# Round 1 of the experts through the loop of pairs, its first gate matrices in halves

## The chip, the cores and the metric

One NeuronCore of a Trainium2 chip runs the whole program in one launch. The metric is the device time of one execution in microseconds (us). TensorE is the matrix engine (PE in the profile), VectorE is DVE, ScalarE is ACT, GpSimd is POOL, and SyncE (SP) issues nearly all loads. All weights are read from HBM in 32 bits.

## What is computed

256 tokens of width 1024 pass through two layers with attention (one with latent projections, one with blocks of keys), then through a third layer that mixes linear attention with grouped attention, and then through a layer of 64 experts; a norm ends it. The change touches the experts alone. In the reference:

```python
g_idx = argmax(xt @ w_group + b_group)              # one of 8 groups
top_val, top_idx = top_k(e_logits of that group, 2) # two of its 8 experts
gate = g_w * softmax(top_val)
def run_block(xb, e):                               # D_MODEL 1024, D_EXPERT 512
    h = silu(xb @ w_gate[e]) * (xb @ w_up[e])
    return h @ w_down[e]
y = sum over a token's two experts of gate * run_block
```

## The kernel before

**Rounds.** The dense layers run first. The 64 experts follow in 16 rounds of 4 (ROUNDS, GROUP), numbered from 0. Every expert gets 32 slots for tokens (SLOTS); a loop for more tokens stands at the end and is skipped when no expert has more. Each round picks its tokens by a product with a one-hot matrix, computes gate and up, the SiLU (ScalarE) and the product with up (VectorE), turns the result, computes the down product, and adds the round's output to four PSUM banks by a closing sum (`sum_round`, L2917).

**Two kinds of round.** Rounds 0, 1 and 15 take one expert after another (`expert_round`, `expert`; gate and up L2824, down L2841). Rounds 2 to 14 take two pairs each (`paired_round`): the contraction axis of both experts of a pair shares the 128 partitions, 64 each, so that a partition holds 16 rows of a gate matrix, 32 KB in one piece (`pair_gate_up`, L2943), and the down matrices of both stand together (`down_of_pair`, L2853). These 13 rounds are a hardware loop (`Fori`) on every engine. At its top tokens are picked by L2929; a small product, L2956, stands before each gate/up.

**Loads.** Each expert has three matrices of 2 MB: gate, up and down. All are issued by SP, in program order, into one queue. Before each issue SP waits until the buffer is free: `hidden_taken(n)` until TensorE has finished the gate/up products of n experts, `down_taken(n)` the same for down. The buffers are `ring` (six slots of 2 MB, which held the dense layers' weights), `spare` and `extra` (4 MB each, over what attention used; the three names `spare`, `extra` (over the tile `qk`) and `second_set` are one stretch of memory), `early_down` (2 MB) and `late_down` (four pieces of 512 KB). Pairs use `first_set` (ring slots 0 to 3) and `second_set` in turn for gate and up, and one buffer for down, `down_pair` (ring slots 4 and 5).

**Round 0.** `load_first_experts` interleaves the first twelve matrices with the end of the dense layers. Gate/up and down of the four experts: expert 0 ring 0 and 1, ring 2; expert 1 extra, ring 5; expert 2 ring 3 and 4, `early_down`; expert 3 spare, `late_down`.

**Round 1 and the passage to pairs.** Behind these, SP loads gate and up of expert 4 into ring 0 and 1 in quarters of 512 KB, 4 KB per partition. The first three wait for `first_part_used`, which TensorE raises after every second chunk of expert 0's gate/up, the last for its end. A piece of `late_down` stands between them. Then come down 5 (after `down_taken(1)`), gate/up 6, down 4, gate/up 5, down 6, gate/up 7 and down 7 (after `down_taken(5)`), each into a buffer that one expert of round 0 or 1 has left. The pairs 8-9 and 10-11 follow by `load_pair`, the down matrices of 10-11 after `down_taken(10)`, and the rest by `load_further_pairs` in a loop. In that loop the gate and up of a pair wait for the pair before the last, and its down matrices for the down product of the pair just before.

Of the kernel before, what the change touches and what calls it, by code (L numbers as in the profile page):

```python
# [30 lines left out]
KD = D // P  # L31
# [168 lines left out]
def build(nc, t):  # L200

    where, const_cols = const_layout()
    with ExitStack() as ctx:
# [250 lines left out]
        second_gate_up_landed = [sem(f"second_gate_up_landed{i}") for i in range(GROUP)]  # L454
        second_down_landed = [sem(f"second_down_landed{i}") for i in range(GROUP)]
# [156 lines left out]
        def _(sp):  # L612
# [70 lines left out]

            def load_pair(e, q, frees):

                for name, k, free in (("w_gate_2", 0, frees[0]), ("w_up_2", 1, frees[1])):
                    free()
                    src = t[name][0, bass.ds(e, 2)].rearrange("e (p c) f -> (e p) (c f)", c=2 * KD)
                    sp.dma_start(weight_sets[q][:, k, :], src).then_inc(gate_up_landed[q], 16)
                frees[2]()  # L690
                for parity in range(2):
                    src = t["w_down_2"][0, bass.ds(e + parity, 1)].rearrange("e (f k) n -> f (e k n)", k=2 * 4)
                    sp.dma_start(down_pair[parity::2, :], src).then_inc(down_landed[parity], 16)  # L693
# [56 lines left out]
            def load_first_experts():  # L750
# [7 lines left out]
                gate_or_up("w_up_2", 3, spare[:, 1, :], first_gate_up_landed[3])  # L758
                sp.wait_ge(gla_intra, 2)
                down(2, early_down[:], first_down_landed[2])  # L760
                gate_or_up("w_up_2", 1, extra[:, 1, :], first_gate_up_landed[1])
                sp.wait_ge(scores_in_psum, UNIT0["g"] + UNITS_G)
                gate_or_up("w_gate_2", 1, extra[:, 0, :], first_gate_up_landed[1])
                sp.wait_ge(gla_gated, 2)
                sp.wait_ge(out_in_psum, OUT0["g"] + TILES)
                gate_or_up("w_gate_2", 3, spare[:, 0, :], first_gate_up_landed[3])
                projected("w_out_2", 0)
                down(1, ring[:, 5, :], first_down_landed[1])
                gate_or_up("w_gate_2", 2, ring[:, 3, :], first_gate_up_landed[2])
# [3 lines left out]
                gate_or_up("w_up_2", 2, ring[:, 4, :], first_gate_up_landed[2])  # L773
# [16 lines left out]
            down(5, ring[:, 2, :], second_down_landed[1])  # L790
            hidden_taken(2)()
            for k, name in enumerate(("w_gate_2", "w_up_2")):
                gate_or_up(name, 6, extra[:, k, :], second_gate_up_landed[2])
            down_taken(2)()
            down(4, ring[:, 5, :], second_down_landed[0])
            hidden_taken(3)()
            for k, name in enumerate(("w_gate_2", "w_up_2")):
                gate_or_up(name, 5, ring[:, 3 + k, :], second_gate_up_landed[1])
            down_taken(3)()
            down(6, early_down[:], second_down_landed[2])  # L800
            hidden_taken(4)()
            for k, name in enumerate(("w_gate_2", "w_up_2")):
                gate_or_up(name, 7, spare[:, k, :], second_gate_up_landed[3])
            down_taken(5)()
            down(7, ring[:, 5, :], second_down_landed[3])

            def fifth_used():

                hidden_taken(6)()
                down_taken(6)()  # L810
# [96 lines left out]
        def _(act):  # L907
# [440 lines left out]
        def _(dve):  # L1348
# [888 lines left out]
        def _(pe):  # L2237
# [625 lines left out]
            def gate_up_of(n, i):  # L2863

                if n == 0:
                    return (ring[:, 0:2, :], extra, ring[:, 3:5, :], spare)[i]
                if n == 1 and i >= 2:
                    return (extra, spare)[i - 2]
                if n == 1:
                    return ring[:, 3 * (i % 2):3 * (i % 2) + 2, :]  # L2870
                return ring[:, 2 * (i % 2):2 * (i % 2) + 2, :]

            def down_of(n, i):

                if n == 0:
                    return (ring[:, 2, :], ring[:, 5, :], early_down, late_down)[i]
                if n == 1:
                    return (ring[:, 5, :], ring[:, 2, :], early_down, ring[:, 5, :])[i]
                return ring[:, 4 + i % 2, :]

            def expert(n, i, fixed=None, unsignalled=0):
# [6 lines left out]
                elif fixed == 1:  # L2888
                    pe.wait_ge(second_gate_up_landed[i], 32 if i else 128)
# [175 lines left out]
```

## Time and profile before

| what | us |
|---|---|
| median of 3 runs (1324.2 to 1325.58) | 1325.14 |
| profiled execution | 1324.78 |
| its span | 1322.9 |
| TensorE busy, share of the span | 1054.4, 80% |
| VectorE busy | 440.9, 33% |
| ScalarE busy | 271.5, 21% |
| read from HBM over the span | 462.15 MB, 350 GB/s |

The profile shows one execution. Its page cuts the span into 40 slices of 33 us; from slice 14 to slice 39 the DMA engines move 408 to 436 GB/s. A chain of waits followed back from the last instruction names what ended last at each step. "issue" marks time in which an engine waited for nothing that the profile shows. The time from issue to landing of a load includes its time in the queue. A profile of TensorE counts a matmul of the program as two, each with a load of weights.

### The profile page before, as it was taken

To read this page: it belongs to the slowest core of one execution; us is meant where nothing else is said; L and a number is where in the kernel's file an instruction comes from. 1 tells how busy PE (TensorE), PEld (TensorE's weight loads), DVE (VectorE), ACT (ScalarE), POOL (GpSimd) and SP (SyncE) were. 2 spreads that over 40 slices of the span, in tenths; PEclk is the share of its full clock that TensorE was granted. 3 is DMA by queue.
4 is the path that set the end of the run, shared out by engine and by line. 5 is a ranking of instruction groups with operands and counts; after the bars stand their busy time and mean duration, and the time that the engine had idled before them with its cause. 6 is when DMAs were issued, how large, how long until landed. Compare 5 with 4: busy or idle time off the path is not lost.

```text
span 1322.9 us, 28883 instructions
## 1 busy us (share of the span) xinstructions
PE 1054.4 (80%) x12988; PEld 685.3 (52%) x12988; DVE 440.9 (33%) x928; ACT 271.5 (21%) x574; POOL 41.9 (3%) x38
## 2 busy tenths in 40 slices
PE   9999999999999865777485768658686866868685
PEld 6998778888877433343242434334342423434242
DVE  4798776688876211010110101111010101101021
ACT  5655353747562100000000000000000000000001
POOL 0000201002120000000000000000000000000000
PEclk9999999999999988898898988889797979879798
DMA  8572455325397999999999999999999999999996
GB/s 319 170 251 74 160 191 191 100 99 198 120 381 308 415 433 429 408 431 432 436 430 432 436 432 431 433 435 429 434 435 431 431 435 433 430 433 435 426 419 282
DMA packets 52842, 463.93 MB, mean 351 GB/s; under 512 B 6268, under 2 KB 15286, under 8 KB 38071
## 3 DMA queue, kind: packets, MB, share of 16 engines
q1 hardware_dynamic: 52000, 460.81, 83.9%
q10 hardware_dynamic: 790, 2.40, 0.5%
q8 instruction: 37, 0.61, 0.2%
q14 instruction: 15, 0.11, 0.0%
HBM read 462.15 MB, written 1.05 MB: 350 GB/s over the span
## 4 chain that ended last, share of the span: by engine, by line
PE 47%; DMA 41%; DVE 6%; SPq 2%; issue 2%; ACT 1%; POOL 0%; POOLq 0%; DVEq 0%; ACTq 0%
DMA second_set<-in_w_up 37%; PE bank L2276 17%; PE bank L2943 9%; PE bank L2853 8%; PE bank L2247 3%; PE bank L2824 2%; DMA ring<-in_w_up 2%; DMA ring<-in_w_down 2%; PE bank L2841 1%; SPq L693 1%; DVE ring_lo L1407 1%; PE bank L2323 1%; PE bank L2432 1%; PE bank L2340 1%; PE bank L2457 1%
## 5 line engine op out<-in xcount | busy, mean ns | idle before, releaser
L2853 PE MATMUL bank<-ring,early_down 128*64 128x512 f32 x832 | 209.7, 662 | 53.4 <-DVE early_down L2088 46.7
L2276 PE MATMUL bank<-ring_lo,xt_hi 128*128 128x512 f32 (+3 forms) x608 | 192.4, 385 | 1.1 <-DVE mixed_lo L1425 1.0
L2853 PEld LDWEIGHTS bank<-ring,early_down 128*64 128x64 f32 x832 | 67.8, 152 | 181.7 <-issue 150.9
L2956 PE MATMUL bank<-consts 128*32 128x32 f32 x52 | 7.5, 229 | 153.3 <-DMA second_set<-in_w_up 123.8
L1290 ACT ACTIVATE expert_area<-bank 128x128 f32<-128x128 f32 x64 | 15.1, 275 | 555.2 <-PE bank L2943 481.8
L2276 PEld LDWEIGHTS bank<-ring_lo,xt_hi 128*128 128x128 f32 x608 | 110.6, 188 | 21.9 <-issue 1.5
L2943 PE MATMUL bank<-second_set,expert_area 64*32 64x256 f32 x3328 | 120.0, 454 | 1.4 <-issue 1.4
L2943 PE MATMUL bank<-ring,expert_area 64*32 64x256 f32 x3328 | 101.8, 401 | 3.5 <-issue 3.5
L2086 DVE TENSOR_TENSOR early_down<-expert_area,bank 128x128 f32<-128x128 f32 x52 | 17.4, 374 | 242.2 <-ACT expert_area L1290 242.2
L2943 PEld LDWEIGHTS bank<-second_set,expert_area 64*32 64x32 f32 x3328 | 70.4, 127 | 45.6 <-issue 28.0
L2106 DVE COPY consts<-bank 64x512 f32<-64x512 f32 x26 | 18.0, 694 | 218.5 <-PE bank L2853 218.5
L2956 PEld LDWEIGHTS bank<-consts 128*32 128x32 f32 x52 | 4.2, 125 | 166.5 <-DMA second_set<-in_w_up 135.2
L2276 PE MATMUL bank<-ring_lo,xt_lo 128*128 128x512 f32 (+2 forms) x224 | 85.0, 379 | 0.0
L2943 PEld LDWEIGHTS bank<-ring,expert_area 64*32 64x32 f32 x3328 | 70.2, 113 | 26.7 <-issue 8.2
L1300 ACT COPY consts<-bank 64x512 f32<-64x512 f32 x26 | 15.0, 578 | 257.2 <-PE bank L2853 257.2
L2917 PE MATMUL bank<-consts,expert_area 128*128 128x512 f32 x120 | 55.1, 601 | 14.9 <-DVE consts L2106 12.8
L2929 PEld LDWEIGHTS bank<-consts,wide 128*64 128x64 f32 x1664 | 51.0, 138 | 9.9 <-issue 9.9
L1407 DVE TENSOR_TENSOR ring_lo<-ring,ring_lo 128x2048 fp32r<-128x2048 f32 (+3 forms) x30 | 50.6, 1709 | 10.4 <-ACT ring_lo L972 10.1
L2929 PE MATMUL bank<-consts,wide 128*64 128x64 f32 x1664 | 52.8, 224 | 0.0
L2077 DVE COPY expert_area<-bank 128x256 f32<-128x256 f32 x16 | 6.8, 424 | 134.3 <-PE bank L2816 134.3
L896 POOL TENSOR_TENSOR rstd<-var,power 128x1 f32<-128x1 f32 (+3 forms) x15 | 17.3, 1156 | 1061.8 <-DVE var L2210 898.7
L2917 PEld LDWEIGHTS bank<-consts,expert_area 128*128 128x128 f32 x120 | 21.6, 189 | 48.5 <-issue 48.5
(363 smaller groups left out, 1401.4 us busy)
## 6 DMA issues: line engine op xcount, KB each, us to landing
ring<-in_w_down SPq DMA_DIRECT2D x60, 2048.0 KB, 17.0
ring<-in_w_gate SPq DMA_DIRECT2D x13, 4096.0 KB, 27.0
ring<-in_w_up SPq DMA_DIRECT2D x13, 4096.0 KB, 36.2
second_set<-in_w_gate SPq DMA_DIRECT2D x13, 4096.0 KB, 29.0
second_set<-in_w_up SPq DMA_DIRECT2D x13, 4096.0 KB, 38.2
ring<-in_w_gate SPq DMA_DIRECT2D x6, 2048.0 KB, 13.4
ring<-in_w_up SPq DMA_DIRECT2D x6, 2048.0 KB, 14.6
ring<-in_moba_w_kv SPq DMA_DIRECT2D x4, 2048.0 KB, 8.4
```

The lines of the kernel that those rows point to most:

```text
L896: nc.gpsimd.tensor_tensor(rstd[:, a:a + w], var[:, a:a + w], power[:, 0:w], ALU.pow).then_inc(rsqrt_done, 1)
L1290: nc.scalar.activation(act_g_pair[of], hidden_pair_in[of][:, 0:P], ACT.Silu).then_inc(silu_done, 1)
L1407: last = nc.vector.tensor_tensor(lo, w, hi.bitcast(F32), ALU.subtract)
L2086: nc.vector.tensor_tensor(own[:, of, :, :, of], *gate_up, ALU.mult).then_inc(hidden_ready, 1)
L2106: nc.vector.tensor_copy(expert_out[64 * q:64 * q + 64, 512:1024], pair_down_in[64:128, :]).then_inc(down_drained_dve, 2)
L2247: last = nc.tensor.transpose(tr_bank[n % 2][0:cols, P * i:P * i + rows], x, ident[0:rows, 0:rows])
L2276: last = nc.tensor.matmul(dst, x, w[:, c, :], start=(piece == 0 and c == 0 and n == 0), stop=(piece == 1 and c == per - 1 and n == 2))
L2824: last = nc.tensor.matmul(hidden_in[SLOTS * j:SLOTS * j + SLOTS, :], picked[:, c, SLOTS * i:SLOTS * i + SLOTS], both[:, :, c, j, :], start ...
L2853: last = nc.tensor.matmul(pair_down_in[64 * half:64 * half + 64, :], turned, down_pair[:, at:at + 512], start=(k == 0), stop=(k == 7))
L2917: nc.tensor.matmul(final_sum[tile][half][:], back[:, P * tile:P * tile + P], expert_out[:, 512 * half:512 * half + 512], start=False, stop ...
L2929: last = nc.tensor.matmul(bank[c // 8][64 * parity:64 * parity + 64, 64 * (c % 8):64 * (c % 8) + 64], rows[:, tile, c % 8, :, c // 8], slo ...
L2943: last = nc.tensor.matmul(hidden_pair_in[parity][SLOTS * j:SLOTS * j + SLOTS, :], picked_pairs[rows, c, SLOTS * q:SLOTS * q + SLOTS], both ...
```

## The change

Round 1 becomes the first turn of the loop of pairs on TensorE, VectorE and ScalarE; `expert_round(1)` goes, with its semaphores. The matrices of round 0 trade buffers, so that the experts 0 and 1 leave ring 0 to 3: expert 0 ring 0 and 1, ring 4; expert 1 ring 2 and 3, ring 5; expert 2 spare, `early_down`; expert 3 extra, `late_down`. The order of waits in `load_first_experts` is the same; gate 1 takes the second place, down 0 the last.

Behind them SP now loads the gate matrices of pair 4-5 in four pieces of 1 MB, 8 KB per partition: the first halves of ring 0 and 1 after `first_part_used` 2, the second after expert 0's gate/up. The up matrices follow in one load of 4 MB after `hidden_taken(2)`, the down matrices after `down_taken(2)`, gate and up of pair 6-7 after `hidden_taken(3)` and `hidden_taken(4)`, its down matrices after `down_taken(6)`. From pair 8-9 on the loop of further pairs, now of 13 rounds, issues the rest. The bytes are the same.

```diff
-                down(0, ring[:, 2, :], first_down_landed[0])
+                gate_or_up("w_gate_2", 1, ring[:, 2, :], first_gate_up_landed[1])
...
-                gate_or_up("w_up_2", 2, ring[:, 4, :], first_gate_up_landed[2])
+                down(0, ring[:, 4, :], first_down_landed[0])
...
-            for part in range(4):
-                if part < 3:
-                    sp.wait_ge(first_part_used, part + 1)
+            for part in range(2):
+                if part == 0:
+                    sp.wait_ge(first_part_used, 2)
                 else:
                     hidden_taken(1)()
-                at = slice(1024 * part, 1024 * part + 1024)
-                for k, name in enumerate(("w_gate_2", "w_up_2")):
-                    sp.dma_start(ring[:, k, at], t[name][0, 4].rearrange("(p c) f -> p (c f)", c=KD)[:, at]).then_inc(
-                        second_gate_up_landed[0], 16)
-                if part == 2:
+                for k in range(2):
+                    at = slice(SLOT * k + 2048 * part, SLOT * k + 2048 * part + 2048)
+                    sp.dma_start(first_set[:, 0, at], pair_of("w_gate_2", GROUP)[:, at]).then_inc(gate_up_landed[0], 16)
+                if part == 0:
                     load_late_down(2)
-            down_taken(1)()
-            down(5, ring[:, 2, :], second_down_landed[1])
             hidden_taken(2)()
...
+            sp.dma_start(first_set[:, 1, :], pair_of("w_up_2", GROUP)).then_inc(gate_up_landed[0], 16)
             down_taken(2)()
...
-            down_taken(5)()
-            down(7, ring[:, 5, :], second_down_landed[3])
...
-            load_pair(8, 0, (hidden_taken(5), fifth_used, down_taken(8)))
-            load_pair(10, 1, (hidden_taken(8), hidden_taken(7), down_taken(10)))
-            load_further_pairs(3 * GROUP, ROUNDS - 4)
+            load_down_pair(GROUP)
+            load_pair(GROUP + 2, 1, (hidden_taken(3), hidden_taken(4), down_taken(6)))
+            load_further_pairs(2 * GROUP, ROUNDS - 3)
...
-            expert_rounds(2, 0)
-            with act.Fori(2, ROUNDS - 1) as r:
+            expert_rounds(1, 0)
+            with act.Fori(1, ROUNDS - 1) as r:
...
-            expert_round(1, 1)
             nc.vector.memset(hidden_zeros, 0.0)
-            with dve.Fori(2, ROUNDS - 1) as r:
+            with dve.Fori(1, ROUNDS - 1) as r:
                 paired_round(r)
...
-            for n in range(2):
-                expert_round(n, fixed=n)
+            expert_round(0, fixed=0)
             pe.wait_ge(routing_ready, 1)
             most = pe.value_load(largest[0:1, 0:1], min_val=0, max_val=SEQ)
-            with pe.Fori(2, ROUNDS - 1) as r:
+            with pe.Fori(1, ROUNDS - 1) as r:
                 paired_round(r)
```

## Rows read from the trace of the kernel before

**Rows 1.** Stretches: from:to, length, busy of each engine, PE clock, DMA share, GB/s.

```profile
427.00:433.00 6.00, 4.85 (x90) 2.93 (x85) 3.50 (x15) 0.28 (x1) 0.00 (x0) 1.00 0.95 330
452.00:468.00 16.00, 13.77 (x154) 8.47 (x146) 4.15 (x11) 2.28 (x4) 0.00 (x0) 1.00 1.02 433
520.00:538.00 18.00, 13.27 (x161) 6.11 (x162) 1.71 (x4) 0.55 (x2) 0.00 (x0) 0.81 0.99 426
538.00:545.00 7.00, 2.35 (x38) 0.95 (x42) 0.69 (x1) 0.58 (x1) 0.00 (x0) 0.71 0.92 337
600.00:658.00 58.00, 38.50 (x718) 21.11 (x718) 6.76 (x15) 2.04 (x6) 0.00 (x0) 0.91 1.01 434
```

**Rows 2.** Chain that ended last, by time: start, length, what (a load: issue, to landing).

```profile
498.63 44.69 DMA second_set<-in_w_up
...
565.55 36.69 DMA second_set<-in_w_up
...
680.32 38.25 DMA second_set<-in_w_up
```

**Rows 3.** Timeline of rounds 0 and 1: start, length, engine (SPq issues loads), line, operation.

```profile
431.20 1.93 PE L2841 MATMUL bank<-ring,consts 128*32 128x256 f32 x32 [1.15 <-DVE consts L2096]
...
432.30 0.54 SPq L785 DMA_DIRECT2D ring<-in_w_up  x1
...
449.73 0.33 SPq L670 DMA_DIRECT2D spare<-in_w_gate  x1
...
453.84 3.67 PE L2917 MATMUL bank<-consts,expert_area 128*128 128x512 f32 x8 [1.08 <-DVE consts L2101]
...
468.19 0.33 SPq L674 DMA_DIRECT2D ring<-in_w_down  x1
```

**Rows 4.** Timeline of round 2, the first of pairs; in brackets the idle time before.

```profile
513.31 0.44 PE L2956 MATMUL bank<-consts 128*32 128x32 f32 x2 [7.80 <-DMA ring<-in_w_up]
...
513.68 5.34 PE L2943 MATMUL bank<-ring,expert_area 64*32 64x256 f32 x127
...
520.02 3.69 PE L2943 MATMUL bank<-ring,expert_area 64*32 64x256 f32 x128 [1.00 <-issue]
...
526.21 0.37 PE L2943 MATMUL bank<-ring,expert_area 64*32 64x256 f32 x1 [2.51 <-issue]
...
529.15 9.56 PE L2853 MATMUL bank<-ring,early_down 128*64 128x512 f32 x32 [2.20 <-DVE early_down L2088]
...
538.77 1.12 SPq L693 DMA_DIRECT2D ring<-in_w_down  x2
...
553.34 1.50 PE L2943 MATMUL bank<-second_set,expert_area 64*32 64x256 f32 x39 [1.43 <-issue]
```

**Rows 5.** Timeline of round 3, the second of pairs.

```profile
564.53 3.67 PE L2917 MATMUL bank<-consts,expert_area 128*128 128x512 f32 x8 [0.98 <-DVE consts L2106]
...
568.13 4.06 PE L2929 MATMUL bank<-consts,wide 128*64 128x64 f32 x128
...
573.51 7.14 PE L2943 MATMUL bank<-ring,expert_area 64*32 64x256 f32 x256
...
583.22 7.09 PE L2853 MATMUL bank<-ring,early_down 128*64 128x512 f32 x32 [2.20 <-DMA ring<-in_w_down]
...
590.35 1.16 SPq L693 DMA_DIRECT2D ring<-in_w_down  x2
```

**Rows 6.** Loads issued about 345.5, 415.0, 432.4, 468.2: count, KB each, us to landing.

```profile
ring<-in_w_gate SPq DMA_DIRECT2D x1, 2048.0 KB, 8.1
...
ring<-in_w_up SPq DMA_DIRECT2D x1, 2048.0 KB, 13.0
...
ring<-in_w_up SPq DMA_DIRECT2D x1, 512.0 KB, 12.4
...
ring<-in_w_down SPq DMA_DIRECT2D x1, 2048.0 KB, 25.6
```

**Rows 7.** DMA queues, kind: packets, MB, share of 16 engines (the program code that was fetched).

```profile
q8 instruction: 37, 0.61, 0.2%
```

More of the change, by code:

```diff
@@ L453, in build @@
         first_part_used = sem("first_part_used")
-        second_gate_up_landed = [sem(f"second_gate_up_landed{i}") for i in range(GROUP)]
-        second_down_landed = [sem(f"second_down_landed{i}") for i in range(GROUP)]
         gate_up_landed = [sem(f"gate_up_landed{i}") for i in range(2)]
@@ L682, in load_expert, with pair_of, load_down_pair @@
                 down(e, ring[:, 4 + parity, :], down_landed[parity])
+            def pair_of(name, e):
+                return t[name][0, bass.ds(e, 2)].rearrange("e (p c) f -> (e p) (c f)", c=2 * KD)
+            def load_down_pair(e):
+                for parity in range(2):
+                    src = t["w_down_2"][0, bass.ds(e + parity, 1)].rearrange("e (f k) n -> f (e k n)", k=2 * 4)
+                    sp.dma_start(down_pair[parity::2, :], src).then_inc(down_landed[parity], 16)
             def load_pair(e, q, frees):
@@ L687, in load_pair @@
                     free()
-                    src = t[name][0, bass.ds(e, 2)].rearrange("e (p c) f -> (e p) (c f)", c=2 * KD)
-                    sp.dma_start(weight_sets[q][:, k, :], src).then_inc(gate_up_landed[q], 16)
+                    sp.dma_start(weight_sets[q][:, k, :], pair_of(name, e)).then_inc(gate_up_landed[q], 16)
                 frees[2]()
-                for parity in range(2):
-                    src = t["w_down_2"][0, bass.ds(e + parity, 1)].rearrange("e (f k) n -> f (e k n)", k=2 * 4)
-                    sp.dma_start(down_pair[parity::2, :], src).then_inc(down_landed[parity], 16)
+                load_down_pair(e)
             def projected(name, b):
@@ L788, in _ @@
                     load_late_down(2)
-            down_taken(1)()
-            down(5, ring[:, 2, :], second_down_landed[1])
             hidden_taken(2)()
-            for k, name in enumerate(("w_gate_2", "w_up_2")):
-                gate_or_up(name, 6, extra[:, k, :], second_gate_up_landed[2])
+            sp.dma_start(first_set[:, 1, :], pair_of("w_up_2", GROUP)).then_inc(gate_up_landed[0], 16)
             down_taken(2)()
-            down(4, ring[:, 5, :], second_down_landed[0])
-            hidden_taken(3)()
@@ L797, in _ @@
[L797 to L803, printed above, removed]
-            down_taken(5)()
-            down(7, ring[:, 5, :], second_down_landed[3])
-            def fifth_used():
-                hidden_taken(6)()
-                down_taken(6)()
@@ L2865, in gate_up_of @@
                 if n == 0:
[L2866 to L2870, printed above, removed]
+                    return (ring[:, 0:2, :], ring[:, 2:4, :], spare, extra)[i]
                 return ring[:, 2 * (i % 2):2 * (i % 2) + 2, :]
@@ L2875, in down_of @@
                 if n == 0:
-                    return (ring[:, 2, :], ring[:, 5, :], early_down, late_down)[i]
-                if n == 1:
-                    return (ring[:, 5, :], ring[:, 2, :], early_down, ring[:, 5, :])[i]
+                    return (ring[:, 4, :], ring[:, 5, :], early_down, late_down)[i]
                 return ring[:, 4 + i % 2, :]
+            pieces_of_first = 16 * (4 + 1)
+            paired_loads = (pieces_of_first + 32 * (ROUNDS - 3), 32 * (ROUNDS - 2))
             def expert(n, i, fixed=None, unsignalled=0):
@@ L2887, in expert @@
                     pe.wait_ge(first_gate_up_landed[i], 32)
[L2888 to L2889 removed]
                 else:
[L2891 removed]
+                    pe.wait_ge(gate_up_landed[i % 2], 64 * (n - (ROUNDS - 1)) + (paired_loads[i % 2] + 32 * (i // 2) + 32
                                                                            - 32 * unsignalled * (i % 2)))
@@ L2902, in expert @@
                     pe.wait_ge(first_down_landed[i], 64 if i == 3 else 16)
-                elif fixed == 1:
-                    pe.wait_ge(second_down_landed[i], 16)
                 else:
-                    pe.wait_ge(down_landed[i % 2], 32 * (n - 2) + (16 * (i // 2) + 16 - 16 * unsignalled * (i % 2)))
+                    pe.wait_ge(down_landed[i % 2], 32 * (n - 1) + (16 * (i // 2) + 16 - 16 * unsignalled * (i % 2)))
                 if i:
@@ L2952, in paired_round @@
                 for q in range(2):
-                    pe.wait_ge(gate_up_landed[q], 32 * (n - 2) + 32)
+                    pe.wait_ge(gate_up_landed[q], 32 * (n - 1) + (32, pieces_of_first)[q == 0])
                     if q == 0:
@@ L2962, in paired_round @@
                     for landed in down_landed:
-                        pe.wait_ge(landed, 32 * (n - 2) + (16 * q + 16))
+                        pe.wait_ge(landed, 32 * (n - 1) + (16 * q + 16))
                     down_drained(GROUP * n + 2 * q)
```

11 lines of the change are left out of this document (5 added, 6 removed).

## The prediction

> **What bounds the kernel now.** I read the slices of the stretches first, then the chain of waits, then the timeline around the change. In the paired rounds the DMA engines never pause: 434 GB/s in the stretch of 58 us, while TensorE is busy for 38.5 of them [rows 1]. The chain says the same: each round it waits for the up matrices of the second pair, and these land at 565.55 + 36.69 = 602.24 and, two rounds on, at 680.32 + 38.25 = 718.57 [rows 2]. A round of six loads of 4096 KB thus takes 116.33 / 2 = 58.17 us, one such load 9.69, a load of 2048 KB 4.85. A load's own time from issue to landing is mostly queueing; what counts is whether the queue ever runs empty.
>
> From the first experts on, then, the end of the kernel is the sum of the loads plus the time in which the queue was thin. The slices show two thin places. In 427 to 433 the rate is 330 GB/s, and in 538 to 545 it is 337 [rows 1]. The first is where the 512 KB quarters are issued; I put its loss at 6.00 x (1 - 330/434) = 1.4 us. The second follows the issue of the down matrices at 538.77, for which SP had waited until TensorE had finished the first paired down product [rows 4]; the up matrices ahead of them land at 498.63 + 44.69 = 543.32 [rows 2], so only 4.55 us of work was left in the queue. Its price, by landings: the last load of round 1 lands at 468.19 + 25.6 = 493.79 [rows 3, 6], the up matrices of round 3's second pair at 602.24. Between them lie 11 loads of 4096 KB, 106.6 us at 9.69, and 108.4 passed: **1.8 us lost**.
>
> **What stays.** The bytes, the tail and the twelve steps by which the first four experts' matrices come. Their places trade buffers: where down 0 came early, gate 1 now comes, and down 0 is last. In before the matrix in that last place lands 13.0 us after an issue at about 415.0, so at 428.0 [rows 6]; the first down product starts at 431.20 [rows 3]. Cover 3.2 us, cost nothing; if it were gone, every us would push what follows on TensorE. Round 0 itself is unchanged, and its closing sum starts at 453.84 [rows 3]. Semaphores, the memset moved ahead on VectorE, the ScalarE loop of one turn: less than a us each and beside TensorE's own waits, nothing.
>
> **What goes.** The quarters: eight loads of 512 KB, the last landing at 432.30 + 12.4 = 444.7 [rows 3, 6], become four of 1 MB, of which the first two wait for the second signal where the first quarter waited for the first. I give them the 1.4 us above (bounds: none, and all of the 3 us by which rates below 434 could have delayed 444.7). Round 1 with single experts goes too, and with it the early release of its buffers: before, SP was let through piece by piece, its last single wait ending at 468.19 [rows 3] with 25.6 us of queue still ahead.
>
> **What comes.** Gate and up of pairs 4-5 and 6-7 and the down matrices of 4-5 are all released by round 0, the last by its fourth gate/up product at 449.73 [rows 3]. That is four loads of 9.69 behind the last piece: the queue is dry at 444.7 - 1.4 + 4 x 9.69 = **482.1** (483.5 without the gain of the pieces). The next load, the down matrices of 6-7, now waits until the **down product of 4-5** is done, since one buffer holds the down matrices of a pair. Behind this wait on SP stand the further pairs' gate and up. So the question is when TensorE finishes that product:
>
> Closing sum starts 453.84 [rows 3]; from there to the picking of tokens 568.13 - 564.53 = 3.60, to the first gate/up matmul 573.51 - 568.13 = 5.38, the gate/up product 7.14, from its end to the down product 583.22 - (573.51 + 7.14) = 2.57, and to SP's issue 590.35 - 583.22 = 7.13 [rows 5]. That is 479.66 if the first pass were like a later one. It isn't: in before's first pass the gate/up product stops twice with nothing waited for, 1.00 and 2.51 us, and the second pair once, 1.43 [rows 4]; later rounds have it in one piece [rows 5]. The stops are 128 matmuls with their 128 weight loads apart (x128 between them, then 1 + 32 and a few + 217, close to twice 128), and the instruction queue moved pieces of 0.61 MB / 37 = 16 KB [rows 7]: 256 instructions, if one is 64 bytes. I read them as code that arrives late: 526.21 - 520.02 = 6.2 us a piece, where the matmuls need 3.6. Round 1 is now the first pass, so I add 1.00 + 2.51 = 3.51. (Taking out round 1's 426 matmuls shifts the borders by 426 - 3 x 128 = 42 matmuls; with borders at the 42nd matmul of the picking and the 42nd and 170th of gate/up and 6.2 us a piece I get 1.0 + 2.6, the same.) The sum is 479.66 + 3.51 = **483.2**.
>
> A rule of the Trainium skill speaks against this term. "Runtime: NRT & Kernel Launch", section on instruction fetch mechanics, has the sequencer fetch the next 16 KB while it executes the current one, and calls the cost of a border mostly hidden; by it the sum would end with 479.7 instead of 483.2. Its block size agrees with the queue's row; the rows with 1.00 and 2.51 us do not agree with "hidden" in this code.
>
> The queue is dry by then, so the next load pays the whole way from an idle queue: 8.1 us for 2048 KB, as with the load issued alone at 345.5 [rows 6], of which 3.25 is not data. The two halves land at 483.2 + 8.1 + 4.85 = 496.1, where before the last of the same bytes landed at 493.79: **+2.3 us**. From there on the 1.8 of before falls away: the code has then been through once, the next down wait ends at about 496.1 + 7.6 = 503.7, and gate and up ahead of it last until 496.1 + 19.4 = 515.5, the 11.8 us of lead that a steady round has (590.35 against 602.24) [rows 2, 5]. Total +2.3 - 1.8 = **+0.5 us**. The profiled execution took 1324.78 (span 1322.9), 0.36 under the median of the runs; 1325.3 on its scale, **1325.6** as a median. What the pieces gain does not reach the end: it only makes the queue dry earlier.
>
> **Rivals.**
> (1) *The code comes in time.* The issue is at 479.7, the halves land at 492.6 by the idle rule, 491.8 by the queue. That is 1.2 ahead of before, and 3.0 with the 1.8: 1322.1; with a thin queue costing about 1.2, as with the 4.55 us lead at 538.77, 1323.3. I take 1322.7. Against it: the stops of before, though there the queue's pressure was the same [rows 1, 4]. Chance 0.15.
> (2) *Slower: TensorE falls to its low clock in the first paired pass.* The stops and the gap to the down product leave it idle for some 5 us in 8. In before the first paired down product took 9.56 us, against 7.09 later, in a stretch with a granted clock of 0.81 (2.4 GHz for part of it, 1.2 for the rest), and the first 127 matmuls of gate/up 5.34 where 127/256 x 7.14 is 3.54 [rows 1, 4, 5]. The first alone gives +2.5: 1328.1; both 1329.9. It decides from an issue later than 485.3 on. For it: before's own rows; against it: before had idled 7.80 us for its matrices ahead of that pass [rows 4], and TensorE now comes from steady work at a clock of 1.00 in 452 to 468 [rows 1]. I take 1328.6, chance 0.30.
> (3) *The gain as meant: the queue never dries.* The halves land at 491.8, the end is 2.0 + 1.8 earlier: 1321.3. It needs an issue before 478.7, 1 us ahead of what warm code allows. Chance 0.05.
>
> **How the numbers follow.** Forecast +0.5 with 0.50, rivals 0.15, 0.30, 0.05. The range goes from the low end of (1) to the high end of (2): 1322.0 to 1330.0. A measurement of this kernel tells about 0.2%, 2.65 us, from no change: below 1322.5 lie (3) and a third of (1), 0.10; above 1327.8 lies (2), 0.30; within, 0.60.
>
> **What would show it.** Right: a thin place at 482 to 487 in the rates, none later; SP's issue of the down matrices of 6-7 at 482 to 485, their last landing near 496, two stops in the first paired gate/up product. Wrong: that landing at 492 or less (code or queue better than I think), or past 498 (clock, or a third stop). The pieces' landing near 443 would show that their gain is real and lost again.

## The result and the profile after

| | before | after |
|---|---|---|
| median, 12 runs each | 1325.14 us (1323.86 to 1327.63) | 1329.12 us (1326.77 to 1332.26) |
| profiled execution (its span) | 1324.78 (1322.9) | 1328.38 (1326.6) |
| ratio of after to before, 95% interval | | 1.0030 (1.0021 to 1.0038) |

The change makes the kernel slower by 4.0 us. The forecast was +0.5; the second rival (TensorE at its low clock in the first paired pass) had 1328.1 to 1329.9, and that is what came. The time is lost once, at the passage from round 0 to round 1, and stays to the end.

Stretches of after, in the columns of [rows 1] (from:to, length, busy of PE, PEld, DVE, ACT, POOL, PE clock, DMA share, GB/s):

```profile
427.00:433.00 6.00, 4.85 (x90) 2.90 (x86) 3.34 (x14) 0.28 (x2) 0.00 (x0) 1.00 0.95 357
...
470.00:475.00 5.00, 4.81 (x84) 2.78 (x84) 0.15 (x1) 0.55 (x2) 0.00 (x0) 0.66 1.01 429
...
477.00:486.00 9.00, 8.99 (x42) 3.33 (x50) 0.09 (x1) 0.15 (x1) 0.00 (x0) 0.81 0.34 144
...
480.00:486.00 6.00, 6.00 (x36) 2.17 (x40) 0.09 (x1) 0.15 (x1) 0.00 (x0) 0.96 0.06 25
...
538.00:545.00 7.00, 0.00 (x0) 0.00 (x0) 0.00 (x0) 0.00 (x0) 0.00 (x0) 0.54 1.01 435
600.00:658.00 58.00, 38.70 (x718) 21.18 (x718) 6.75 (x15) 2.05 (x6) 0.00 (x0) 0.88 1.00 433
```

Read the last column first. The thin place of [rows 1] at 538 to 545 is gone (337 became 435), the stretch with the pieces is a little better (330 became 357), and a steady round is what it was (434, now 433). What is new stands at 480 to 486: 25 GB/s, the queue is empty. In just these 6 us TensorE is busy for all 6.00: it works on the product for whose buffer SP waits. The column before the last two says how: the granted clock was 0.66 in 470 to 475 and 0.81 in 477 to 486, so for part of both stretches TensorE ran at 1.2 GHz instead of 2.4.

The timeline of after, TensorE in the closing sum of round 0 and the first pair of round 1, and SP's next issue (start, length, engine, line, operation; in brackets the idle time before it and what ended it):

```profile
453.64 3.67 PE L2893 MATMUL bank<-consts,expert_area 128*128 128x512 f32 x8 [1.08 <-DVE consts L2085]
...
462.27 1.52 PE L2919 MATMUL bank<-ring,expert_area 64*32 64x256 f32 x46
464.05 3.69 PE L2919 MATMUL bank<-ring,expert_area 64*32 64x256 f32 x128 [0.26 <-issue]
469.98 4.46 PE L2919 MATMUL bank<-ring,expert_area 64*32 64x256 f32 x82 [2.24 <-issue]
...
477.01 8.78 PE L2836 MATMUL bank<-ring,early_down 128*64 128x512 f32 x32 [2.20 <-DVE early_down L2072]
...
485.83 1.12 SPq L690 DMA_DIRECT2D ring<-in_w_down  x2
```

The gate/up product stops twice with nothing to wait for, after its 46th and its 174th matmul. After the second stop 82 matmuls take 4.46 us, where a later round's 7.14 for 256 [rows 5] makes 2.29 of them. The down product takes 8.78 against 7.09 [rows 5], and SP issues right behind its end.

The stops are code that comes late, as the prediction read them. The code queue of [rows 7] moved one piece of 16 KB in 462 to 473, and it started at 467.62, when the second stop was about to begin (467.74):

```profile
q8 instruction: 1, 0.02, 0.6%
```

The next matmul followed 2.36 us after that start. At the other stops, in after, in before and in the runs below, it followed 2.27 to 2.53 us after the start of a piece, though these stops are 0.19 to 3.06 us long: how long a stop is goes by how late its piece starts.

Loads of after by their issue (KB of one, us from issue to landing): the gate pieces issued last, at 429.9; the up matrices of 6-7, at 449.5; the two down matrices of 6-7, at 485.8 and 486.35.

```profile
ring<-in_w_gate SPq DMA_DIRECT2D x1, 1024.0 KB, 12.9
...
second_set<-in_w_up SPq DMA_DIRECT2D x1, 4096.0 KB, 33.5
...
ring<-in_w_down SPq DMA_DIRECT2D x1, 2048.0 KB, 7.9
...
ring<-in_w_down SPq DMA_DIRECT2D x1, 2048.0 KB, 13.2
```

And the chain that ended last, as in [rows 2]:

```profile
511.10 36.88 DMA second_set<-in_w_up
568.25 37.92 DMA second_set<-in_w_up
```

The queue of loads is dry at 449.53 + 33.5 = 483.04; the last bytes of round 1 land at 486.35 + 13.2 = 499.54, which is 5.75 later than before's 493.79; the up matrices of 14-15 land at 568.25 + 37.92 = 606.17, which is 3.93 later than before's 602.24. Between the two lie 106.63 us, just 11 x 9.69. So the 1.8 us that before lost in this stretch is not lost here, and 5.75 - 1.8 = 3.9 is what is left; the spans differ by 3.7.

### The profile page after: what moved, and what is told of

Read it like the earlier page. It is cut to its first block, busy times and chain, and to the rows that moved or that the text cites. A ratio compares the mean times of both kernels' runs of the same rounds, so it can differ in the third digit from the quotient of the medians.

```text
span 1326.6 us, 29495 instructions
## 1 busy us (share of the span) xinstructions
PE 1051.4 (79%) x13280; PEld 688.3 (52%) x13280; DVE 438.3 (33%) x920; ACT 267.9 (20%) x567; POOL 41.8 (3%) x38
## 4 chain that ended last, share of the span: by engine, by line
PE 49%; DMA 39%; DVE 6%; issue 2%; SPq 2%; ACT 1%; POOL 0%; DVEq 0%; POOLq 0%; ACTq 0%
DMA second_set<-in_w_up 37%; PE bank L2259 17%; PE bank L2919 10%; PE bank L2836 9%; PE bank L2230 3%; DMA ring<-in_w_down 2%; PE bank L2807 2%; SPq L690 1%; DVE ring_lo L1391 1%; PE bank L2824 1%; PE bank L2306 1%; PE bank L2415 1%; DVE early_down L2072 1%; PE bank L2323 1%; PE bank L2440 1%
## 5 line engine op out<-in xcount | busy, mean ns | idle before, releaser
L2836 PE MATMUL bank<-ring,early_down 128*64 128x512 f32 x896 | 217.3, 641 | 62.4 <-DVE early_down L2072 42.5
L2836 PEld LDWEIGHTS bank<-ring,early_down 128*64 128x64 f32 x896 | 71.9, 147 | 193.2 <-issue 162.1
L2919 PE MATMUL bank<-second_set,expert_area 64*32 64x256 f32 x3584 | 123.7, 441 | 0.0
L2919 PE MATMUL bank<-ring,expert_area 64*32 64x256 f32 x3584 | 110.9, 404 | 2.5 <-issue 2.5
L2919 PEld LDWEIGHTS bank<-second_set,expert_area 64*32 64x32 f32 x3584 | 74.7, 124 | 43.1 <-issue 23.2
L2919 PEld LDWEIGHTS bank<-ring,expert_area 64*32 64x32 f32 x3584 | 76.3, 113 | 31.0 <-issue 10.9
L2905 PEld LDWEIGHTS bank<-consts,wide 128*64 128x64 f32 x1792 | 54.9, 138 | 10.6 <-issue 10.6
L2905 PE MATMUL bank<-consts,wide 128*64 128x64 f32 x1792 | 56.8, 224 | 0.0
L2109 DVE TENSOR_TENSOR expert_area<-bank,pair_gain 128x512 f32<-128x512 f32 x28 | 19.4, 691 | 92.5 <-PE bank L2905 92.5
```

The lines of the kernel that those rows point to most:

```text
L2109: nc.vector.tensor_tensor(picked_pairs[:, 8 * half:8 * half + 8, :], bank[half][:].rearrange("p (c s) -> p c s", c=8), gains.to_broadcast( ...
L2836: last = nc.tensor.matmul(pair_down_in[64 * half:64 * half + 64, :], turned, down_pair[:, at:at + 512], start=(k == 0), stop=(k == 7))
L2905: last = nc.tensor.matmul(bank[c // 8][64 * parity:64 * parity + 64, 64 * (c % 8):64 * (c % 8) + 64], rows[:, tile, c % 8, :, c // 8], slo ...
L2919: last = nc.tensor.matmul(hidden_pair_in[parity][SLOTS * j:SLOTS * j + SLOTS, :], picked_pairs[rows, c, SLOTS * q:SLOTS * q + SLOTS], both ...
```

## The experiments

Two theories stood against each other. **Theory A**: the end moves one for one with SP's issue of the down matrices of 6-7, since the queue is empty by then; whatever makes TensorE later there (code stops, low clock) is paid in full. **Theory B**: the loss is in the loads themselves (the new pieces, other packets, the new places of the buffers), and TensorE's lateness only stands beside it.

### Putting a load in front of the wait

`s_gate_ahead` leaves TensorE's program alone. SP issues the gate matrices of the next pair, whose buffer is already free, before it waits for the down buffer, and the up matrices after it; the end of the loads follows the same order. `sq_gate_ahead_quarters` is the same with before's quarters.

```diff
-                        load_pair(e, q, (used, used, down_taken(e)))
+                        load_gate_or_up(0, e, q, used)
+                        down_taken(GROUP * r + (first + 2 * q - 2))()
+                        load_down_pair(GROUP * r + (first + 2 * q - 2))
+                        load_gate_or_up(1, e, q, used)
```

> The changed kernel with another order of loads: SP issues the gate matrices of the following pair ahead of its wait for the down buffer, from pair 8-9 on (gate 8-9, wait, down 6-7, up 8-9, and so in each pair, with the last single experts ordered to suit). Waits, buffers and bytes stay. Theory (the queue runs dry in round 1, because the down matrices of 6-7 wait for TensorE's first paired down product with nothing queued behind the up matrices of 6-7): the gate matrices cover the wait, the down matrices of 6-7 land without a pause, about 6.8 us earlier than 499.54 net of what they come behind, so 1329.1 - 6.8 = 1322.3; up to 1324 if the new order costs something at the end. Rival 1 (the halves of 8 KB packets or their later first issue cost the time): no change, 1329. Rival 2 (a turn more of the loop of pairs costs it): 1328 to 1329.

Measured: 1322.13 us beside 1324.35 for before, ratio 0.9985 (0.9976 to 0.9994). Its timeline, SP and TensorE, and one stretch:

```profile
471.12 5.33 PE L2930 MATMUL bank<-ring,expert_area 64*32 64x256 f32 x82 [3.06 <-issue]
...
476.63 0.35 SPq L695 DMA_DIRECT2D ring<-in_w_gate  x1
...
479.27 8.78 PE L2847 MATMUL bank<-ring,early_down 128*64 128x512 f32 x32 [2.20 <-DVE early_down L2083]
...
488.23 1.21 SPq L690 DMA_DIRECT2D ring<-in_w_down  x2
```

```profile
480.00:486.00 6.00, 6.00 (x22) 2.25 (x20) 0.00 (x0) 0.00 (x0) 0.00 (x0) 0.72 0.97 421
```

Here TensorE is even later than in after: a stop of 3.06 us, 82 matmuls in 5.33, the down issue at 488.23 instead of 485.83. But the queue has the gate matrices from 476.63 on, and 480 to 486 runs at 421 GB/s instead of 25. The up matrices of 14-15 land at 599.7, 6.5 earlier than in after. TensorE's lateness costs only where the queue is empty: that is theory A. The pieces, packets and places of the buffers are those of after, so theory B falls. This kernel is faster than after and faster than before.

> The same order of loads, and the first gate matrices in eight quarters of 512 KB (4 KB packets, the three signals of the kernel before) in place of four halves. Theory: with a queue that never runs dry the gain of the halves counts, so the quarters cost it again: their last piece should land near 444.7 where the halves' lands at 442.8, 1.9 us, so 1.9 us slower than the kernel with halves and this order, about 1324.2. Rival 1: as fast as it, or faster.

Measured: 1323.68 us, ratio 0.9990 (0.9981 to 0.9998), 1.55 us above the halves. The intervals overlap, so the gain of the halves is not shown, though it is near the 1.4 that the slices had given them; in the two profiles the last piece lands at 444.05 and 442.83, 1.2 apart where 1.9 was expected.

### The halves by themselves

`q_quarters` puts the quarters of before back into after.

```diff
-            for part in range(2):
-                if part == 0:
-                    sp.wait_ge(first_part_used, 2)
+            for part in range(4):
+                if part < 3:
+                    sp.wait_ge(first_part_used, part + 1)
```

> The changed kernel with the first gate matrices in eight quarters of 512 KB again; the rest as changed. Theory: the pieces only set when the queue runs dry (about 483 or 485), not when SP refills it (485.8, by TensorE), so 1329.1 within 0.6 us. Rival 1 (the halves cost): 1 to 3 us faster. If instead the gain of the halves did reach the end in the changed kernel: 1.9 us slower, 1331.

Measured: 1330.05 us, ratio 1.0040 (1.0027 to 1.0053): a little above what was expected, and no difference from after that the intervals show. The last quarter lands at 443.45, 0.65 us behind the halves; SP's issue comes at 486.13, as it must, for TensorE sets it. So the halves are not what made the kernel slower, and behind an empty queue they can't make it faster. That settles the pieces by themselves.

`h_before_halves` is the halves alone in the kernel before.

```diff
-            for part in range(4):
-                if part < 3:
-                    sp.wait_ge(first_part_used, part + 1)
+            for part in range(2):
+                if part == 0:
+                    sp.wait_ge(first_part_used, 2)
```

> The kernel before with one part of the change alone: the gate and up matrices of expert 4 in halves of 1 MB (8 KB packets, after the second signal and after the end of gate/up) in place of quarters. Theory: here the queue stays full behind them until 538, and what waits there waits for loads, so the gain of the halves reaches the end: 1.4 to 1.9 us faster, 1323.2 to 1323.7. Rival 1 (halves cost): slower by 1 us or more.

Measured: 1323.93 us beside 1324.85, ratio 0.9996 (0.9987 to 1.0005). A miss: the gain isn't shown, and in its profile the last piece lands at 445.0, no earlier than before's 444.7. In after and in the kernel above the halves had other buffers and other loads around them.

### The same delay of TensorE in both kernels

`d_later_tensore` gives TensorE 32 matmuls more (64 in the profile) between round 0 and the loop, whose results nobody uses.

```diff
+            for _ in range(32):
+                nc.tensor.matmul(bank[2][0:SLOTS, 2 * P:4 * P], ident[:, 0:SLOTS], consts[:, 0:2 * P],
+                                 start=True, stop=True)
             with pe.Fori(1, ROUNDS - 1) as r:
```

> The changed kernel with 32 further matmuls (64 in the profile, 128x256, some 3.65 us) on TensorE between round 0 and the loop of pairs; their result is not used. Theory: SP's refill waits for TensorE, so the end is later by what reaches the first paired down product: 3.65 us, less about 0.7 that the first stop for late code gives back, +2.9 us, about 1332.0. The borders of the code's pieces move by 64 matmuls: the stops should come behind about the 110th and the 238th matmul of the first paired gate/up, where the changed kernel has them behind the 46th and the 174th. Rival 2 (a turn more of the loop costs it): no change.

Measured: 1337.9 us, ratio 1.0096 (1.0081 to 1.0111). Timeline of TensorE, and stretches over the gate/up product's end and over the down product:

```profile
457.17 14.00 PE L3016 MATMUL bank<-consts 128*32 128x256 f32 x64
...
476.13 3.25 PE L2919 MATMUL bank<-ring,expert_area 64*32 64x256 f32 x110
480.55 4.51 PE L2919 MATMUL bank<-ring,expert_area 64*32 64x256 f32 x146 [1.17 <-issue]
...
487.62 7.09 PE L2836 MATMUL bank<-ring,early_down 128*64 128x512 f32 x32 [2.20 <-DVE early_down L2072]
...
502.71 3.61 PE L2919 MATMUL bank<-second_set,expert_area 64*32 64x256 f32 x57 [2.09 <-issue]
...
508.70 8.78 PE L2836 MATMUL bank<-ring,early_down 128*64 128x512 f32 x32 [2.38 <-DVE early_down L2072]
```

```profile
480.00:487.00 7.00, 4.87 (x148) 3.10 (x148) 1.44 (x4) 0.56 (x2) 0.00 (x0) 1.00 0.01 2
487.00:495.00 8.00, 7.38 (x42) 2.96 (x50) 0.46 (x2) 0.24 (x1) 0.00 (x0) 1.00 0.01 2
```

The size of the insertion was wrong by far: 14.00 us, 219 ns a matmul. Its use for the question is not: the issue came at 494.74, 8.9 later than in after, the up matrices of 10-11 landed 8.84 later, and the median is 8.8 higher. That is one for one, as theory A wants. Of the 14.0 us some 5.1 came back: the gate/up product took 8.93 instead of 12.17 (one stop of 1.17, the rest at full clock) and the down product 7.09 instead of 8.78, both at a granted clock of 1.00. That the queue is empty all the while shows in the last column, 2 GB/s. Of the two stops that were expected the first came after the 110th matmul, as it should if the borders of the code move with the insertion; behind the 238th there was none, and the next stood in the second pair (2.09 us).

`db7_before_tensore_busy` puts 16 such matmuls (7.09 us) ahead of the first paired gate/up product in the kernel before, where TensorE had waited for its matrices.

```diff
+            for _ in range(16):
+                nc.tensor.matmul(bank[2][0:SLOTS, 2 * P:4 * P], ident[:, 0:SLOTS], consts[:, 0:2 * P],
+                                 start=True, stop=True)
```

> The kernel before with 16 further matmuls (32 in the profile) on TensorE between round 1 and the loop of pairs; 32 such took 14.0 us, so 7.0 here, about the 7.80 us that TensorE waits there for loads; their result is not used. Theory (in the kernel before TensorE's first paired pass has this slack, in the changed one none): no loss, 1325.1 within 0.7. Second question, the clock: with the idle time filled, the first down product of pairs should run at about 7.1 instead of 9.56 us and SP's issue come 2 to 4 us before 538.77. If the low clock there has another cause, it stays at about 9.6. Rival (time on TensorE ahead of the loop costs here as well as in the changed kernel): up to 7 us slower.

Measured: 1324.29 us beside 1325.13, ratio 0.9995 (0.9986 to 1.0005). Its timeline:

```profile
499.54 7.09 PE L3041 MATMUL bank<-consts 128*32 128x256 f32 x32
...
521.43 1.24 PE L2943 MATMUL bank<-ring,expert_area 64*32 64x256 f32 x33 [2.25 <-issue]
...
525.24 10.07 PE L2853 MATMUL bank<-ring,early_down 128*64 128x512 f32 x32 [2.20 <-DVE early_down L2088]
...
535.36 1.12 SPq L693 DMA_DIRECT2D ring<-in_w_down  x2
```

Before had slack here: TensorE can do 7 us of other work, in the time in which it waited for its matrices, at no cost. The same pass that costs after a microsecond for each microsecond is nearly hidden in before, where the queue still holds work. SP even issued 3.4 us earlier than in before (538.77), as the gate/up product ahead of the stop ran faster, and of that 0.8 us at most shows in the median, within the noise. A busy TensorE ahead of the pass did not keep its clock up through it: the down product took 10.07 us.

### The closing sum out of the way

`l_sum_late` has `sum_round` run behind the next round's first gate/up product and ahead of `turn_weights`. It was meant to use the 2.57 us in which TensorE idles there, so that less of it stands ahead of SP's issue.

```diff
+                        sum_round(n - 1)
...
-                sum_round(n)
```

> The changed kernel with each round's closing sum moved behind the first gate/up product of the next round (the last before round 15). Theory: TensorE's path to the first paired down product loses the sum's 3.6 us in front, and gets back about 1.5 of it between gate/up and down (3.67 + 0.44 where 2.57 was idle); with less idle time there the down product may also run at 7.1 instead of 8.78 us. SP's issue then comes at 482.1 to 483.8 instead of 485.8 and the end 2.0 to 3.7 us earlier, 1325.4 to 1327.1. Rivals 1 and 2: no change, 1329.

Measured: 1329.72 us, ratio 1.0036 (1.0023 to 1.0049). A miss. Timeline of TensorE, and the stretches of the sum and of the down product:

```profile
467.19 2.38 PE L2919 MATMUL bank<-ring,expert_area 64*32 64x256 f32 x75 [2.24 <-issue]
469.50 3.70 PE L2893 MATMUL bank<-consts,expert_area 128*128 128x512 f32 x8
...
473.04 0.38 PE L2799 MATMUL bank<-consts,expert_area 128*128 128x128 f32 x2
...
475.62 8.78 PE L2836 MATMUL bank<-ring,early_down 128*64 128x512 f32 x32 [2.21 <-DVE early_down L2072]
```

```profile
470.00:476.00 6.00, 3.79 (x12) 1.65 (x12) 1.72 (x4) 0.02 (x1) 0.00 (x0) 1.00 1.00 429
476.00:485.00 9.00, 9.00 (x55) 3.46 (x59) 0.48 (x1) 0.54 (x1) 0.00 (x0) 0.81 0.42 180
```

The sum filled nothing. The down product waits for VectorE, VectorE waits for the turned weights (L2799), and these now stand behind the sum: from the end of gate/up to the down product 6.05 us pass instead of 2.57, and the gap of 2.21 is still there. SP's issue came 1.4 earlier all the same (484.44), because the gate/up product ran at full clock behind its stop (75 matmuls in 2.38 us), and the up matrices of 10-11 landed 1.3 earlier (546.7), which fits theory A. But the sum stands ahead of the down product in every round, and SP has less time in hand: it issued at 539.71 with the queue lasting to 546.66, 6.95 instead of a steady round's 11.8. By round 5 most of the gain was gone (up matrices of 22-23 at 780.3; in after 742.55 + 38.13 = 780.68). What exactly is lost in each of these rounds stays open.

### After once more

`a_again` is after, unchanged, for what the same kernel does in another execution.

> The changed kernel once more, on the chip of the next two, as their yardstick: slower than the kernel before by 0.2 to 0.4%, 1328 to 1330.

Measured: 1329.59 us, ratio 1.0039 (1.0025 to 1.0052). Its profiled execution was the shortest of the five, 1326.19 (span 1324.4). Its timeline, TensorE and SP, and the two stretches that stood above at 0.66 and 0.81:

```profile
469.74 2.77 PE L2919 MATMUL bank<-ring,expert_area 64*32 64x256 f32 x82 [2.52 <-issue]
...
475.09 8.78 PE L2836 MATMUL bank<-ring,early_down 128*64 128x512 f32 x32 [2.20 <-DVE early_down L2072]
...
483.91 1.91 SPq L690 DMA_DIRECT2D ring<-in_w_down  x2
```

```profile
470.00:475.00 5.00, 2.89 (x84) 1.72 (x68) 1.71 (x4) 0.56 (x2) 0.00 (x0) 1.00 0.98 423
...
477.00:486.00 9.00, 9.00 (x110) 4.03 (x112) 0.69 (x1) 0.58 (x1) 0.00 (x0) 0.89 0.46 166
```

This is the cleanest comparison for theory A, since nothing was edited, though it is one execution beside one. The 82 matmuls ran at a clock of 1.00 and took 2.77 us instead of 4.46; SP issued 1.92 earlier, the up matrices of 10-11 landed 1.82 earlier (509.44 + 36.72 = 546.16), and the span is 2.2 shorter. The low clock in the gate/up product alone is worth about 1.7 of the 4.0 us, and it doesn't come in every execution.

### What the 1.8 us of before were

The prediction put before's 1.8 us between 493.79 and 602.24 down to the thin queue at 538. `bs_before_gate_ahead` fills that place: the order of loads of `s_gate_ahead`, from the second pair of round 2 on, in the kernel before. `bsh_before_both` adds the halves.

```diff
-            load_pair(8, 0, (hidden_taken(5), fifth_used, down_taken(8)))
-            load_pair(10, 1, (hidden_taken(8), hidden_taken(7), down_taken(10)))
+            load_gate_or_up(0, 8, 0, hidden_taken(5))
+            load_gate_or_up(1, 8, 0, fifth_used)
+            down_taken(8)()
+            load_down_pair(8)
+            load_gate_or_up(0, 10, 1, hidden_taken(8))
+            load_gate_or_up(1, 10, 1, hidden_taken(7))
```

> The kernel before with the gate matrices of the following pair ahead of SP's wait for the down buffer, from the second pair of round 2 on. Theory: the thin queue at 538 goes, 1.8 us, and the end's other order gives back up to 1.5 of it: 1323.3 to 1324.8. Rival 2: no change, 1325.1.

Measured: 1324.49 us beside 1324.85, ratio 1.0000 (0.9991 to 1.0010). The stretch that ran at 337 GB/s:

```profile
538.00:545.00 7.00, 2.02 (x36) 0.99 (x42) 0.69 (x1) 0.58 (x1) 0.00 (x0) 0.72 1.02 440
```

The queue is full there now, and yet the up matrices of 14-15 land at 601.4, with the last bytes of round 1 at 493.26: 108.1 us for 11 loads, still 1.5 more than 106.6. Split at the landing of the up matrices of 10-11, the traces show two losses and not one:

| kernel | last load of round 1 to up 10-11 (5 loads, 48.45 us) | up 10-11 to up 14-15 (6 loads, 58.17 us) | GB/s in 538 to 545 |
|---|---|---|---|
| before | 49.53, lost 1.1 | 58.92, lost 0.8 | 337 |
| `h_before_halves` | 48.5, lost 0 | 60.36, lost 2.2 | 304 |
| `db7_before_tensore_busy` | 50.0, lost 1.6 | 58.16, lost 0 | 435 |
| `bs_before_gate_ahead` | 50.0, lost 1.6 | 58.1, lost 0 | 440 |
| `bsh_before_both` | 49.7, lost 1.2 | 58.5, lost 0.3 | 431 |

The second loss goes with the thin queue: 0.8 and 2.2 where the rate is low, 0 to 0.3 where the queue is full. So it is at most 0.8 of before's 1.8. The first lies ahead of the thin place and varies between 0 and 1.6 from one profile to the next. It comes with a full queue too (429 GB/s in 500 to 538 in `bs_before_gate_ahead`), after has none of it, and its cause stays open. That the median of `bs_before_gate_ahead` did not fall has a further reason: from the landing of the last full up matrices to that of the last load it takes 70.1 us with its order of the last loads, before 68.7.

> The kernel before with both: halves for expert 4 and the gate matrices ahead of the wait. Theory: the two add up, 1.4 to 1.9 and 0.3 to 1.8 us: 1321.4 to 1323.4, about as fast as the changed kernel with the gate matrices ahead; whether round 1 runs in pairs is then worth nothing. If pairs in round 1 are worth something by themselves, that one stays ahead by over 1 us.

Measured: 1323.54 us, ratio 0.9992 (0.9983 to 1.0001). `s_gate_ahead`, which has round 1 in pairs, stays 1.4 us ahead (0.9 by the ratios to before), with overlapping intervals: that the pairs in round 1 are worth something of their own is not shown.

### The end of the loads

`s2_gate_ahead_old_end` is `s_gate_ahead` with before's order for the last round's loads.

```diff
-            hidden_taken(e - 2)()
-            gate_or_up("w_gate_2", e, ring[:, 0, :], gate_up_landed[0])
             down_taken(e - 2)()
             load_down_pair(e - 2)
+            hidden_taken(e - 2)()
+            for k, name in enumerate(("w_gate_2", "w_up_2")):
+                gate_or_up(name, e, ring[:, k, :], gate_up_landed[0])
```

> The changed kernel with the gate matrices ahead of the wait, but with the order of the last single experts as in the kernel before (down 58-59 directly behind up 58-59). Theory: its lead at that wait is only some 2.5 us, which costs about 1.5 us by a thin queue, and down 58-59 land 3.5 us earlier for TensorE, which saves about as much: 1321.5 to 1323.0, no clear difference from the other end order; over 5 us faster than the changed kernel.

Measured: 1324.03 us, ratio 0.9995 (0.9986 to 1.0005): 1.9 above `s_gate_ahead` (1.3 by the ratios to before, with overlapping intervals) and above the range expected, a miss. One stretch near the end, first of `s_gate_ahead`, then of this kernel:

```profile
1235.00:1245.00 10.00, 7.47 (x212) 4.69 (x216) 0.69 (x1) 0.58 (x1) 0.00 (x0) 1.00 1.01 433
```

```profile
1235.00:1245.00 10.00, 9.60 (x201) 5.28 (x204) 0.69 (x1) 0.58 (x1) 0.00 (x0) 1.00 0.59 220
```

The old order waits for the down buffer with no gate matrices ahead of it. In before that was safe: its down matrices 58-59 were issued at 1232.67 and the queue lasted to 1242.16, 9.5 us more; with the loads in the new order it leaves the queue empty once more, at 220 GB/s. From the landing of the last full up matrices to that of the last load pass 73.0 us, with `s_gate_ahead` 70.2. It is the fault of after at 480 once more, at another place.

## Why the prediction was off

The measured time lies inside the stated range, but near its upper end, where the second rival put it with a chance of 0.30. The main forecast of +0.5 was too low by 3.5 us.

**Right.** DMA bounds the kernel, and its loss lies where the queue runs empty: after 500 nothing was lost any more (11 loads in 106.63 us). The twelve first steps cost nothing: down 0 landed at 428.06 and its product started at 430.99, a cover of 2.9 us. The queue of loads was dry at 483.04 (forecast 482.1). The pieces landed at 442.8, near the 443.3 of the sum, and their gain was lost again at the wait, as said. The stops came after the 46th and the 174th matmul (forecast 42nd and 170th). The 1.8 us were not lost again. The shape of the sum held: the end follows from SP's issue behind the down product of 4-5.

**Wrong: the size of two terms**, together 3.4 us, which is the whole difference between the forecast of +0.5 and the 3.9 at the up matrices of 14-15.

The first is SP's issue, forecast at 483.2 and measured at 485.83. Step by step:

| step | forecast | after | difference |
|---|---|---|---|
| closing sum starts | 453.84 | 453.64 | -0.20 |
| to the first gate/up matmul | 8.98 | 8.63 | -0.35 |
| stops in gate/up | 3.51 | 2.50 | -1.01 |
| matmuls of gate/up | 7.14 | 9.67 | +2.53 |
| to the down product | 2.57 | 2.57 | 0.00 |
| down product to SP's issue | 7.13 | 8.82 | +1.69 |
| sum | | | +2.66 |

Two rows carry it, and the low clock is most of both. Of the +2.53 in the matmuls of gate/up 1.7 are what `a_again` saves at a clock of 1.00 behind a like stop (2.77 instead of 4.46); the other 0.8 are spread over the three parts. The +1.69 is the down product. The prediction had these prices, from before's own first paired pass, and set them aside in its second rival, because before had idled ahead of that pass and after comes from steady work. That reason fell: `db7_before_tensore_busy` fills most of the idle time ahead of the pass, and the down product takes 10.07 us. The step that failed is thus the choice of rows for the sum: 7.14 and 7.13 come from round 3 [rows 5], a round at full clock, and were taken for what a pass costs once its code is there. Other rounds of before, which have no stop, show the low clock too. This is its round 6:

```profile
748.01 8.82 PE L2943 MATMUL bank<-ring,expert_area 64*32 64x256 f32 x256
...
759.41 8.78 PE L2853 MATMUL bank<-ring,early_down 128*64 128x512 f32 x32 [2.20 <-DVE early_down L2088]
```

There it costs nothing: the down product ends at 768.2, and the queue has work until the up matrices of 22-23 land at 776.73. Behind an empty queue the sum should have carried some 1.7 us for each of the two products as likely, and not as a rival alone.

The stops themselves were shorter, 0.26 + 2.24 instead of 1.00 + 2.51. They speak against the code coming in time, the first rival. The Trainium skill ("Runtime: NRT & Kernel Launch", instruction fetch mechanics) calls the cost of a border mostly hidden; the trace disagrees at the second border, 2.24 us here, 2.52 in `a_again` and 3.06 in `s_gate_ahead`, and agrees nearly at the first, 0.26.

The second term is the landing behind an empty queue: 499.54 - 485.83 = 13.71 us after the issue for the two down matrices, forecast 8.1 + 4.85 = 12.95, so +0.76. The first of them took 7.9 us, less than the 8.1; the second came 5.8 behind it and not 4.85.

**Right in size, half right in cause: the 1.8 us.** They are not lost in after, but at most 0.8 of them were the thin queue at 538. The prediction's own figures could have shown it: from 493.79 to the up matrices of 10-11 at 543.32 pass 49.53 us for five loads of 9.69, so 1.1 was lost before the thin place could matter. The thin place in the slices and the whole loss in the landings were read as one thing because they lay in the same stretch.

**The gain as meant** can be had. It needs no faster TensorE, only something in the queue ahead of the wait: `s_gate_ahead` is 0.15% (0.06 to 0.24) faster than before, at 1322.1, near the 1321.3 of the third rival.

## What to carry to other kernels

When one buffer is shared by two products and its refill is issued in program order, ask what the queue holds while the issuing engine waits; if it holds nothing, every microsecond of the product ahead, stops and clock too, is lost in the queue one for one. Here one free load moved in front of the wait gained 6 us, and no change of TensorE's program was needed. When a product is moved to a place without slack, cost it by the rows of several passes, the first one among them, and not by one good pass plus the parts that you can explain. A slow stretch in the rates explains a loss in the landings only as far as the landings on both sides of it say so.

## What the runs showed of the hardware

**The low clock comes with a stop and without one.** In first passes with a stop of 2.24 to 3.06 us the down product behind it took 8.78 us (after, `a_again`, `s_gate_ahead`, `l_sum_late`) or 10.07 (`db7_before_tensore_busy`), and in `d_later_tensore` 7.09 behind a stop of 1.17 and 8.78 behind one of 2.09. That looks like a rule, but later rounds break it. With no stop and about the same gap ahead (2.20 to 2.25 us), the first down product took 7.09 us in rounds 3 to 5 of before and 8.78, 8.71 and 8.63 in rounds 6 to 8. So neither the stop nor the gap decides alone; what does stays open.

**It varies between executions of one kernel:** 82 matmuls in 4.46 us at 0.66, and in 2.77 at 1.00.

**The inserted matmuls are slow:** 219 ns each in `d_later_tensore` and 7.09 / 32 = 222 in `db7_before_tensore_busy`, where the same shape in [rows 3] took 1.93 / 32 = 60 ns. The kernel's own write four stripes of 32 PSUM partitions in turn, the inserted ones all the same stripe, each with the start of a new sum. Which of the two makes the difference was not tried.

**The code of a first pass starts to move too late.** In after the piece that ends the second stop starts at 467.62, 0.12 us before TensorE runs out of code; in `s_gate_ahead` at 468.83, 0.77 us after that (468.06); in `d_later_tensore` at 478.11, 1.27 us before (479.38). The matmuls go on 2.36, 2.29 and 2.44 us after these starts, and the stops are 2.24, 3.06 and 1.17 us long. In `d_later_tensore` the next piece started at 481.67, when the queue of loads had just run dry, and there no stop followed. Whether the loads hold such pieces back was not tried.
